# A stick-breaking sweep: one multiply moved from GpSimd to VectorE, and every other MLP square from ScalarE to VectorE

### What is the reference?

```python
# stick-breaking, per head and block of 128 queries
z = q @ k.T * scale
log_beta, log_one_minus = log_sigmoid(z), where(mask, log_sigmoid(-z), 0.0)
tail = cumsum(log_one_minus, reverse=True) - log_one_minus
w = where(mask, exp(log_beta + tail), 0.0)
out = w @ v
# MLP, D_FF = 4096
up = square(relu(hm @ w_up))
x = x + up @ w_down
```

### What was edited?

The multiply `g` of unit u moves from GpSimd to VectorE, just ahead of the two weight products of that unit. These three now come before the scans of the next unit in VectorE's queue, where the two products came behind them. For odd MLP groups ScalarE still writes the ReLU, but VectorE makes the square, as the ReLU times the PSUM bank, so that VectorE's instruction and not the ReLU now releases the bank. Waits are adapted, and GpSimd keeps only the rounding of weights to bf16 in the sweep.

```diff
-                user[main_of[p]] = ('act', 'rl', t, n)
+                user[main_of[p]] = ('dve', 'us', t, n) if n % 2 else ('act', 'rl', t, n)
...
-                        pe.wait_ge(act_done, at['uq', t, half * 16 + 15])
+                        pe.wait_ge(act_done, at['uq', t, half * 16 + 14])
+                        pe.wait_ge(dve_done, at['us', t, half * 16 + 15])
...
-                act.wait_ge(pool_done, at['g', u - 2])
+                act.wait_ge(dve_done, at['g', u - 2])
...
+                if n == 1 and t:
+                    act.wait_ge(dve_done, at['us', t - 1, 31])
...
-                    act.wait_ge(act_done, at['uq', t, n - 2])
+                    act.wait_ge(dve_done if n % 2 else act_done, at['us' if n % 2 else 'uq', t, n - 2])
...
-                own_wait()
-                if n == 16:
-                    act.wait_ge(pe_done, at['dn', t, 7, 1])
-                f(U[:, n % 16, :], RT[n % 2], AF.Square, 'uq', t, n)
+                if n % 2 == 0:
+                    own_wait()
+                    if n == 16:
+                        act.wait_ge(pe_done, at['dn', t, 7, 1])
+                    f(U[:, n % 16, :], RT[0], AF.Square, 'uq', t, n)
...
-            dve.wait_ge(pool_done, at['g', u])
-            dve.wait_ge(dve_done, at['scan', u])
+            dve.wait_ge(act_done, at['beta', u])
+            w = WQK[u % 4][:, 0:nb * 256].rearrange("p (h b two c) -> p h b two c", h=2, two=2, c=64)[:, :, :, 1, :]
+            o = OMB[u % 2][:, 0, :, 1:1 + nb * 64].rearrange("p h (b c) -> p h b c", c=64)
+            tt(w, w, o, ALU.mult, 'g', u)
+            dve.wait_ge(dve_done, at['g', u])
...
+            elif kind == 'up' and n % 2:
+                dve.wait_ge(act_done, at['rl', t, n])
+                if n == 17:
+                    dve.wait_ge(pe_done, at['dn', t, 7, 1])
+                tt(U[:, n % 16, :], RT[1], bank(main_of[p]), ALU.mult, 'us', t, n)
...
         for s, pieces in enumerate(PLAN):
+            if 0 <= s - 1 < N_UNITS:
+                products(s - 1)
             if s < N_UNITS:
                 scans(s)
-            if 0 <= s - 1 < N_UNITS:
-                products(s - 1)
...
         for u in range(N_UNITS):
-            t, pr, i, j, nb, s0 = UNITS[u]
-            pool.wait_ge(act_done, at['beta', u])
-            w = WQK[u % 4][:, 0:nb * 256].rearrange("p (h b two c) -> p h b two c", h=2, two=2, c=64)[:, :, :, 1, :]
-            o = OMB[u % 2][:, 0, :, 1:1 + nb * 64].rearrange("p h (b c) -> p h b c", c=64)
-            t_.up(pool.tensor_tensor(out=w, in0=w, in1=o, op=ALU.mult), 'g', u)
             if u % 4 == 0 and cast < N_CHUNKS:
+                pool.wait_ge(act_done, at['beta', u])
                 round_chunk(CAST_ORDER[cast])
                 cast += 1
```

### What did one profiled run look like?

How to read it: one execution, slowest core, us unless ns; L and a number is a source line. 1 busy time by engine, 2 the same in 40 slices (tenths; PEclk the granted TensorE clock), 3 DMA queues, 4 the chain that set the end, 5 groups by cost and what they waited for, 6 DMA issues and landing times.

```text
span 1978.6 us, 30708 instructions; the slowest of 8 cores (1957.6 to 1978.6 us)
## 1 busy us (share of the span) xinstructions
PE 1378.7 (70%) x8300; PEld 609.8 (31%) x8300; DVE 1283.8 (65%) x2445; ACT 1063.7 (54%) x1875; POOL 402.3 (20%) x388
## 2 busy tenths in 40 slices
PE   0668787888554662777777627777776377984998
PEld 0223333433222221232233313323333133432343
DVE  4357776766666756778799758788997688132122
ACT  1303343333365666686675767868767678314432
POOL 1001011110023322233333213333332233000000
PEclk9869898999756775899999859999997599997899
DMA  9338876776559894566788634667895367563244
GB/s 143 62 40 94 91 94 81 113 113 101 118 114 175 134 139 83 98 138 130 142 171 211 142 64 105 145 133 151 194 196 122 62 122 152 166 203 85 90 145 149
DMA packets 426391, 247.82 MB, mean 125 GB/s; under 512 B 362928, under 2 KB 396720, under 8 KB 424496
## 3 DMA queue, kind: packets, MB, share of 16 engines
q1 hardware_dynamic: 406912, 202.86, 49.4%
q0 software_dynamic: 19312, 43.00, 14.5%
HBM read 192.30 MB, written 35.65 MB: 115 GB/s over the span
## 4 chain that ended last, share of the span: by engine, by line
DVE 29%; PE 27%; ACT 15%; DMA 14%; issue 13%; SPq 1%; DVEq 1%; ACTq 0%; POOL 0%; POOLq 0%
PE ps L387 27%; ACT s_BIGB L616 11%; DVE s_BIGB L818 11%; DMA s_BIGB<-s_BIGB 10%; DVE s_BIGB L1007 7%; DVE s_BIGA L818 2%; ACT L616 2%; DVE s_BIGB L827 2%; DVE s_BIGA L822 2%; DVE s_st L833 1%; DMA s_KT<-s_BIGB 1%; DMA s_BIGB<-xt 1%; SPq L1219 1%; DMA s_BIGA<-s_BIGB 1%; DVE s_BIGB L822 1%
## 5 line engine op out<-in xcount | busy, mean ns | idle before, releaser
L616 ACT ACTIVATE s_BIGB<-ps 128x512 f32<-128x512 f32 (+4 forms) x1105 | 680.5, 691 | 357.5 <-PE ps L387 222.7
L387 PE MATMUL ps<-s_BIGA 128*128 128x512 bf16 (+1 forms) x2688 | 640.2, 391 | 43.6 <-DVE s_BIGA L822 20.0
L1007 DVE TENSOR_TENSOR_SCAN s_BIGB<-s_BIGB 128x257 bf16<-128x257 f32 (+1 forms) x576 | 413.2, 760 | 234.3 <-ACT s_BIGB L616 217.0
L1146 POOL TENSOR_TENSOR s_BIGB<-s_BIGB 128x512 bf16<-128x512 bf16 (+1 forms) x288 | 346.8, 1205 | 785.1 <-ACT s_BIGB L616 785.0
L387 PE MATMUL ps<-s_BIGA,s_BIGB 128*128 128x512 bf16 x1472 | 376.7, 415 | 129.2 <-DVE s_BIGA L822 52.4
L818 DVE TENSOR_TENSOR s_BIGB<-s_BIGB 128x512 bf16<-128x512 bf16 (+3 forms) x673 | 365.3, 582 | 5.5 <-DVE s_BIGB L818 0.5
L387 PEld LDWEIGHTS ps<-s_BIGA 128*128 128x128 bf16 x2688 | 254.6, 101 | 342.9 <-issue 83.3
L387 PEld LDWEIGHTS ps<-s_BIGA,s_BIGB 128*128 128x128 bf16 x1472 | 148.5, 104 | 327.8 <-issue 194.9
L387 PE MATMUL ps<-s_BIGB,s_VV 128*64 128x128 bf16 x2176 | 128.6, 243 | 151.7 <-DMA s_BIGB<-s_BIGB 108.2
L387 PE MATMUL ps<-s_KT,s_sqT 64*128 64x512 bf16 (+1 forms) x576 | 121.6, 413 | 141.4 <-ACT s_BIGB L616 132.5
L818 DVE TENSOR_TENSOR s_BIGB<-ps,s_BIGB 128x256 f32<-128x256 f32 (+2 forms) x176 | 89.3, 541 | 176.8 <-PE ps L387 170.5
(11 more groups left out here) (78 smaller groups left out, 791.5 us busy)
## 6 DMA issues: line engine op xcount, KB each, us to landing
s_BIGA<-wbf SPq DMA_DIRECT2D x184, 512.0 KB, 4.0
wbf<-wsrc POOLq DMA_DIRECT2D x52, 512.0 KB, 10.5
s_BIGB<-xt POOLq DMA_DIRECT2D x16, 512.0 KB, 11.0
s_BIGA<-xt SPq DMA_DIRECT2D x32, 256.0 KB, 4.8
out<-s_BIGA SPq DMA_DIRECT2D x32, 256.0 KB, 3.5
s_BIGA<-win POOLq DMA_DIRECT2D x7, 1024.0 KB, 49.8
s_BIGB<-s_BIGB SPq DMA_TRANSPOSE x320, 3.3
s_BIGA<-memt SPq DMA_DIRECT2D x1, 1024.0 KB, 5.9
```

The lines of the kernel that those rows point to most:

```text
L387: return pe.matmul(out, lhsT, rhs, start=start, stop=stop, skip_group_check=True)
L616: t_.up(act.activation(out=out, in_=in_, func=func, **kw), *name)
L1007: t_.up(dve.tensor_tensor_scan(out=RUN[u % 2][:, hh, 0:n + 1], data0=o[:, 0, hh, 0:n + 1], data1=o[:, 1, hh, 0:n + 1], initial=first, op0= ...
L1146: t_.up(pool.tensor_tensor(out=w, in0=w, in1=o, op=ALU.mult), 'g', u)
```

### How long did it take before?

| what | value |
|---|---|
| median of 3 executions | 1975.7 us |
| profiled execution, its own time | 1980.1 us |
| its span on the slowest core | 1978.6 us |
| TensorE matmul busy | 1378.7 us (70%) |
| VectorE busy | 1283.8 us (65%) |
| ScalarE busy | 1063.7 us (54%) |
| GpSimd busy | 402.3 us (20%) |
| GpSimd multiply `g`, 288 of them | 346.8 us, mean 1205 ns |
| chain that ended last, by engine | VectorE 29%, TensorE 27%, ScalarE 15%, DMA 14%, issue 13% |

### What was expected?

The prediction took the sweep to bound the kernel, VectorE fullest and ScalarE close behind. VectorE's +25 us, less 15 us for ScalarE and a few for earlier products, summed to about +8 us: 1983 us, between 1935 and 2020.

### What happened to the run time?

New time over old: 0.993, so faster.

The changed kernel takes 1964.1 us (median of 6 executions) where the kernel before takes 1978.0 us beside it. The ratio is 0.993, with a 95% interval of 0.9904 to 0.9956, where 8 us slower was forecast. Two of the kernel before's six executions fell in the chip's slower state (2017.1 and 2029.4 us) and don't enter the ratio; the median of the other four is 1974.7 us, so the gain is 11 to 14 us.

A forecast was written before the change was run, and what follows sets the result against it.

The forecast's parts named there:

- the earlier products are worth a few microseconds at best: In the sweep: products made earlier feed the transposes sooner, a gain of a few microseconds at best.
- VectorE's added work: In the sweep: multiplies add about 170 us and odd squares 28 us; after what comes back, net about 50 us more.
- GpSimd's silence: In the sweep: without GpSimd's multiply beside it, VectorE gets back about 105 us on products, perhaps 40 on scans and smaller products.
- Its share on the path: In the sweep: half of VectorE's net added work counts, since half of the slots already are VectorE's: +25 us.
- ScalarE's relief of 15 us: MLP odd squares: ScalarE loses about 25 us of work, 15 us counted, since VectorE's odd slots are now as long.
- the tail would not move: In the tail, TensorE is full and nothing moves.
- The strongest rival: Interference dearer, scans included: VectorE ends with less work, ScalarE's relief counts in full, about 1935 us; faster by over 2%: 0.2.

### Why was the prediction wrong?

The forecast was 8 us slower, 1983 us; measured was 1964.1 us, 11 to 14 us faster, ratio 0.993 (0.9904 to 0.9956). The time lies in the range of 1935 to 2020 us, and the likeliest outcome, within 2%, came; the direction was wrong.

**The main cause of the outcome is the new order in VectorE's queue.** With the two weight products ahead of the next unit's scans and nothing else changed, the kernel took 1938.3 us, ratio 0.979 (0.9755 to 0.9822). Moving `g` from GpSimd to VectorE then gave back 1.4%: with order and `g` changed but no squares moved it took 1965.6 us, ratio 0.993. Moving the squares too added nothing measurable, 0.993. The change is a 2.1% gain and a 1.4% loss in one diff.

**The step that failed: that the earlier products are worth a few microseconds at best.** The forecast looked at the reordering only as an earlier start of the transposes. The order is worth about 42 us (2.1% of 1978). About half is the softmax: a product pair of 1.58 us stood between the scans and the row maximum that ScalarE waited for, while VectorE had just idled 4.08 us for the sigmoids. With the pair moved into that idle time the path from scan to maximum fell from 6.1 to 4.5 us, and with the order changed only in the 27 slots of the sweep that hold softmax work the ratio is 0.990. The order in all other slots alone gives 0.992; there TensorE's wait for transposed weights fell from 108 to 40 us, and VectorE had 24 us less work. Which of the two counts for how much stays open. The forecast's own rows came from residual and MLP stages, where VectorE and ScalarE are packed; none came from the softmax stage, where they wait for each other.

**VectorE's added work was about right.** The forecast was 50 us more; the page shows 61 (1344.8 against 1283.8). Summed over the records of both traces, `g` adds 186 us, 0.68 us for one of full size, where 170 was forecast from 0.6 to 0.7 us. The squares add 43 us where 28 was forecast, since only the 40 between 600 and 1680 us were counted and there are 64. Against that, 165 us came back from GpSimd's silence, where 105 and 40 were forecast: 117 from the products, 35 from the scans, 13 from smaller instructions. So the two sides were each some 20 to 30 us too small and nearly cancelled, which is in part luck. What busy time leaves out is the 0.10 us that VectorE waits for the result of `g` before the first product; with it `g` takes 0.8 us a unit.

**Its share on the path came out, but only in the new order.** Half of the 50 us, 25, was put on the path. Of two kernels in the new order that differ only in who makes `g`, the one with `g` on VectorE is 1.4% slower, about 28 us, for 54 us more busy time (1303.6 against 1249.7). In the old order the same moves, squares included, made the kernel 3.1% slower (2040.5 us), about 61 us for 58 us more busy time: there ScalarE's sigmoids, which need `g` of two units back, waited 262.5 us on VectorE between 600 and 1680 us, against 128.6 in the new order. The forecast, which took the order to be worth next to nothing, had no term for this. The stages where VectorE has work of its own show the cost in the changed kernel: `op`, `x2` and `dn` together took 30 us more, and in a slot of 4.37 us of a projection with a residual VectorE is busy but for pauses of 0.1 us.

**ScalarE's relief of 15 us didn't come.** ScalarE lost 35 us of work, but with all squares on ScalarE the kernel took 1965.6 us and with half on VectorE 1964.1. In the `up` stages VectorE had meanwhile filled up with `g`. With the squares on ScalarE most slots there take 3.1 us. With half of them moved, a slot with an odd group holds `g` and the two products, the scan pair and a square on VectorE (1.55 + 1.40 + 0.67 = 3.6 us; most took 3.55) and an even one 2.95, so the mean of 3.25 is VectorE's where 3.1 had been ScalarE's.

**That the tail would not move held.** From unit 283 to the end it was 315.9 us before and 315.4 after.

**The strongest rival saw part of the mechanism and had the wrong sum.** It said that interference, the slowing of VectorE beside a GpSimd multiply, is dearer than the rows showed, so that VectorE would end with less work than before. A multiply put back on GpSimd in the changed kernel, on a pad that nobody reads, took it from ratio 0.993 to 1.056, so interference can cost 6%; it lengthened a scan from 736 to 856 ns and a product from 507 to 613. But the kernel before had paid this for work that it needed, and on VectorE that work costs more than the interference did: 0.8 us a unit against about 0.6 (165 us over 288 units).

How the two engines interfere can be read in one place of the trace before: GpSimd's multiply starts at 1237.98 us and ends at 1239.37; the product pair starts at 1238.41 and ends at 1239.99, so 0.62 us after GpSimd is done, little less than the 0.73 us that a quiet pair takes. VectorE seems to stand still until GpSimd has finished. The Trainium skill, SBUF — State Buffer, section "SBUF: two separate sides", says the same of a VectorE instruction with two SBUF inputs beside a GpSimd one that reads SBUF: they take a shared pair of ports as an exclusive lock for the whole instruction and don't share bandwidth. The trace agrees nearly, for products and for scans. In the kernel with the order alone changed, a scan pair beside a GpSimd multiply of 1.09 us took 2.21 us against 1.40 us without; the whole of it fell on the first scan (1.57 us, the second 0.72), and the pair ended 1.19 us after GpSimd did. VectorE and GpSimd there:

```profile
1303.66 1.09 POOL L1146 TENSOR_TENSOR s_BIGB<-s_BIGB 128x512 bf16<-128x512 bf16 x1 [1.29 <-ACT s_BIGB L616]
1303.73 2.21 DVE L1007 TENSOR_TENSOR_SCAN s_BIGB<-s_BIGB 128x257 bf16<-128x257 f32 x2
1306.05 0.76 DVE L818 TENSOR_TENSOR s_BIGB<-s_BIGB 128x512 bf16<-128x512 bf16 x2
```

The Trainium skill, Perfetto Trace Analysis, section "Optimizing Scalar/DVE Operations", warns that moving work between these two engines might not help. Here, with the order fixed, leaving `g` on GpSimd was better by 1.4%, in spite of the lock.

### What carries over to other kernels?

When a diff both moves work and reorders a queue, price the two separately, and price the order in every stage of the loop: look for the place where the engine idles for its partner just before doing work that the partner doesn't need. Such work belongs in front of the wait; here that was worth 2.1% and no instruction was saved. Before moving an operation off GpSimd to free VectorE of interference, compare the interference per operation (0.6 us here) with what the operation will cost on VectorE (0.8 us here), and count in the latter the pause before the instruction that needs its result, which busy time doesn't show.

### What was not expected of the hardware?

- A GpSimd multiply on data that nobody reads, one per unit of about four microseconds, made the whole kernel 6% slower (0.993 to 1.056) while VectorE's busy time rose by 166 us.
- With the order changed and `g` still on GpSimd, the interference moved from products to scans: a product fell from 610 to 449 ns and a scan rose from 794 to 905 ns. VectorE's total fell by only 34 us.
- The same reordering is worth more once `g` is on VectorE: from 1.031 to 0.993, 3.7%, against 2.1% with `g` on GpSimd. In the old order ScalarE's sigmoids waited 262.5 us for VectorE's `g` of two units back, in the new one 128.6 us.
